# Sums of squares for two RMS norms: float32 squares added in pairs on VectorE before TensorE sums over the channels

## What was changed

Squares stay in float32, in pairs; VectorE adds the two halves of a pair (new stages QA for the input norm, OA for the output norm) into a bf16 tile, and the ones matmul runs once for each pair. Both norms share three pair buffers and four sum buffers. The plan is changed to place the additions, and the output projections of a few blocks are dealt out differently. The scratch given to the DMA descriptors of GpSimd goes from 8192 to 2048 bytes.

```diff
     def block(l, j, i, oms, pre, early=0):
         close = finishing.pop(0) if finishing else {}
-        put(("AC", l, j, i), *pre.get(0, ()))
+        put(("AC", l, j, i))
+        put_adds()
+        put(*pre.get(0, ()))
         put(("AH", l, j, i), *pooled)
-        put_sums(0)
+        put_sums()
         put(*close.get(1, ()), *pre.get(1, ()))
         put(("AZ", l, j, i), ("UH", l, j, i), *close.get(2, ()), *pre.get(2, ()))
...
         return [
-            {2: [q[0]], 4: [o[0], q[1]]},
-            {1: [o[1]], 2: [q[2]], 4: [o[2], q[3]]},
-            {1: [o[3]], 2: [("PF", l, 0, t)], 3: x[0:2], 4: x[2:4]},
+            {2: [q[0]], 3: [a[0]], 4: [q[1]]},
+            {0: [a[1]], 1: [o[0], o[1]], 2: [q[2]], 3: [a[2]], 4: [q[3]]},
+            {0: [a[3]], 1: [o[2], o[3]], 2: [("PF", l, 0, t)], 3: x[0:2], 4: x[2:4]},
             {1: x[4:5], 2: x[5:6], 3: x[6:8]},
         ]
...
     second = {
         1: [("PQ", 0, 0, 1), ("PQ", 0, 1, 1)],
-        2: [("PO", 0, 0, 1), ("PO", 0, 1, 1), ("PQ", 0, 2, 1), ("PQ", 0, 3, 1)],
-        3: [("PO", 0, 2, 1), ("PO", 0, 3, 1), ("PF", 0, 0, 1)],
+        2: [("QA", 0, 0, 1), ("QA", 0, 1, 1), ("PO", 0, 0, 1), ("PO", 0, 1, 1), ("PQ", 0, 2, 1), ("PQ", 0, 3, 1)],
+        3: [("QA", 0, 2, 1), ("QA", 0, 3, 1), ("PO", 0, 2, 1), ("PO", 0, 3, 1), ("PF", 0, 0, 1)],
...
-    nc = bass.Bass("TRN2", target_bir_lowering=False, dynamic_dma_scratch_size=8192)
+    nc = bass.Bass("TRN2", target_bir_lowering=False, dynamic_dma_scratch_size=2048)
...
-        sq_sb = [sb(f"sq{i}", [128, W], BF16) for i in range(NSQ)]
-        sqp_sb = [sb(f"sqp{i}", [128, W], BF16) for i in range(4)]
+        sq_sb = [sb(f"sq{i}", [128, 2, W], F32) for i in range(3)]
+        sum_sb = [sb(f"sum{i}", [128, W], BF16) for i in range(4)]
...
             # TensorE
-                        for k in (2 * b, 2 * b + 1):
-                            n = KC * (t - 1) + k + 1
-                            e.wait_ge(sqp_done, n)
-                            e.matmul(pre_bank[:, fi:W], lhsT=ones_sb[:], rhs=sqp_sb[n % 4][:, fi:], start=(k == 0),
-                                     stop=(k == KC - 1)).then_inc(sqp_summed, 1)
+                        pair = ("QA", l, b, i)
+                        e.wait_ge(sq_added, nSqAdd[pair])
+                        e.matmul(pre_bank[:, fi:W], lhsT=ones_sb[:], rhs=sum_of(pair)[:, fi:], start=(b == 0),
+                                 stop=(b == 3)).then_inc(pre_summed, 1)
...
             # VectorE
+                    if kind == "QA" or kind == "OA":
+                        n = nSqAdd[s]
+                        f = fi if kind == "QA" else fo
+                        e.wait_ge(sq_done, nSq[("PQ", l, b, i) if kind == "QA" else ("OM", l, 2 * b + 1, i)])
+                        if n > 4:
+                            e.wait_ge(*summed(list(nSqAdd)[n - 5]))
+                        e.tensor_tensor(out=sum_of(s)[:, f:], in0=squares_of(s)[:, 0, f:], in1=squares_of(s)[:, 1, f:],
+                                        op=ALU.add).then_inc(sq_added, 1)
```

More of the change, by code:

```diff
@@ L43, in plan_stages @@
     pooled = []
+    unadded = []
     unsummed = []
@@ L48, in put, with put_out, put_adds, put_sums @@
         order.extend(stages)
-    def put_sums(keep):
-        while len(unsummed) > keep:
-            put(("SM",) + unsummed.pop(0)[1:])
+    def put_out(*oms):
+        for s in oms:
+            put(s)
+            if s[2] % 2 == 1:
+                unadded.append(("OA", s[1], s[2] // 2, s[3]))
+    def put_adds():
+        put(*unadded)
+        unsummed.extend(unadded)
+        unadded.clear()
+    def put_sums():
+        put(*[("SM",) + s[1:] for s in unsummed])
+        unsummed.clear()
     def block(l, j, i, oms, pre, early=0):
         close = finishing.pop(0) if finishing else {}
-        put(("AC", l, j, i), *pre.get(0, ()))
+        ends = [(s[1], s[3]) for s in oms if s[2] == KC - 1]
+        put(("AC", l, j, i))
+        put_adds()
+        put(*pre.get(0, ()))
         put(("AH", l, j, i), *pooled)
         pooled.clear()
-        put_sums(0)
+        put_sums()
         put(*close.get(1, ()), *pre.get(1, ()))
         put(("AZ", l, j, i), ("UH", l, j, i), *close.get(2, ()), *pre.get(2, ()))
-        put(*oms[:early])
-        unsummed.extend(oms[:early])
-        put_sums(2)
+        put_out(*oms[:early])
         put(("AB", l, j, i), *close.get(3, ()), *pre.get(3, ()))
-        put_sums(0)
+        put_adds()
         oms = oms[early:]
         half = (len(oms) + 1) // 2
-        put(*oms[:half])
-        unsummed.extend(oms[:half])
+        put_out(*oms[:half])
         put(("BU", l, j, i))
         pooled.append(("BP", l, j, i))
-        put_sums(0)
-        put(*oms[half:])
-        unsummed.extend(oms[half:])
+        put_sums()
+        put_out(*oms[half:])
         put(*close.get(4, ()), *pre.get(4, ()))
-        for s in oms:
-            if s[2] == KC - 1:
-                finish(s[1], s[3])
+        if ends:
+            finish(*ends[0])
     def finish(l, i):
@@ L94, in norm_of @@
         q = [("PQ", l, h, t) for h in range(4)]
+        a = [("QA", l, h, t) for h in range(4)]
         o = [("PO", l, h, t) for h in range(4)]
@@ L107, in plan_stages @@
     for h in range(4):
-        put(("PQ", 0, h, 0), ("PO", 0, h, 0))
+        put(("PQ", 0, h, 0), ("QA", 0, h, 0), ("PO", 0, h, 0))
     put(("PF", 0, 0, 0), *[("XS", 0, k, 0) for k in range(KC)])
@@ L120, in plan_stages @@
         block(0, j, 0, [], second if j == 0 else third[2 * j - 4] if j > 1 else {})
-        block(0, j, 1, out[0:2] if j == NJ - 1 else [], third[2 * j - 3] if j > 1 else {})
+        block(0, j, 1, out[0:4] if j == NJ - 1 else [], third[2 * j - 3] if j > 1 else {})
     tiles = [(l, i) for l in range(DEPTH) for i in range(NT)]
@@ L128, in plan_stages @@
         if n == 2:
-            share = [out[2:8], oms[0:2], oms[2:5], oms[5:8]]
+            share = [out[4:8], oms[0:2], oms[2:4], oms[4:8]]
         for j in range(NJ):
-            block(l, j, i, share[j], pre[j], early=5 if n == 2 and j == 0 else 0)
+            block(l, j, i, share[j], pre[j], early=4 if n == 2 and j == 0 else 0)
             if n == NT - 1 and j > 0:
@@ L143, in plan_stages @@
     put(*pooled)
[L144 to L147, removed]
+    put_adds()
+    put_sums()
+    put(*first[2])
+    put_out(*out[0:2])
+    put(*first[3], *first[4])
+    put_adds()
+    put_out(*out[2:4])
+    put_sums()
+    put(*second[1], *second[3])
+    put_adds()
+    put_out(*out[4:6])
+    put_sums()
+    put(*second[4])
+    put_adds()
+    put_out(*out[6:8])
+    put_sums()
+    put_adds()
+    put_sums()
+    put(("OR", l, 0, i))
     put(*[("OX", l, m, i) for m in range(KC)])
@@ L176, in build_nc @@
     nXS = count("XS")
+    nQA = count("QA")
+    nOA = count("OA")
+    nSqAdd = count("QA", "OA")
+    pairs = [("QA",) + s[1:] if s[0] == "PQ" else ("OA", s[1], s[2] // 2, s[3])
+             for s in plan if s[0] == "PQ" or (s[0] == "OM" and s[2] % 2 == 0)]
+    nPair = {s: n + 1 for n, s in enumerate(pairs)}
+    squares = [s for s in plan if s[0] in ("PQ", "OM")]
+    nSq, n_squares = {}, 0
+    for s in squares:
+        n_squares += 2 if s[0] == "PQ" else 1
+        nSq[s] = n_squares
     nOM = count("OM")
-    nSM = count("SM")
     nOR = count("OR")
@@ L198, in build_nc @@
     nG = {s: n + 1 for n, s in enumerate(groups)}
-    NB, NOB, NSQ = 6, 12, 4
+    NB, NOB = 6, 12
     with contextlib.ExitStack() as es:
@@ L242, in build_nc @@
         group_done = sem("group_done")
-        sq_summed = sem("sq_summed")
-        sqp_summed = sem("sqp_summed")
+        post_summed = sem("post_summed")
+        pre_summed = sem("pre_summed")
         c_copied = sem("c_copied")
@@ L250, in build_nc @@
         sq_done = sem("sq_done")
-        sqp_done = sem("sqp_done")
+        sq_added = sem("sq_added")
         pre_ln = sem("pre_ln")
@@ L280, in first_out, with squares_of, sum_of, summed @@
             return HALO // 2 * (l + 1) if i == 0 else 0
+        def squares_of(pair):
+            return sq_sb[nPair[pair] % 3]
+        def sum_of(pair):
+            return sum_sb[nSqAdd[pair] % 4]
+        def summed(pair):
+            return (pre_summed, nQA[pair]) if pair[0] == "QA" else (post_summed, nOA[pair])
         def pc(c):
@@ L311, in drained @@
                 return yb_done, nB[u]
-            return sq_done, nOM[s]
+            return sq_done, nSq[s]
         def before(l, i, d):
@@ L419, in _ @@
                     elif kind == "SM":
[L420 to L425, removed]
+                        pair = ("OA", l, b, i)
+                        n = nOR[("OR", l, 0, i)]
+                        if b == 0 and n > 1:
+                            e.wait_ge(post_ln, n - 1)
+                        e.wait_ge(sq_added, nSqAdd[pair])
+                        e.matmul(post_bank[:, fo:W], lhsT=ones_sb[:], rhs=sum_of(pair)[:, fo:], start=(b == 0),
+                                 stop=(b == 3)).then_inc(post_summed, 1)
             @block.scalar
```

(21 more changed lines are left out.)

## What the kernel has to compute

```python
def rmsnorm(x, g):
    inv = lax.rsqrt(jnp.mean(xf * xf, axis=-1, keepdims=True) + RMS_EPS)
    return (xf * inv).astype(x.dtype) * g

for l in range(DEPTH):                       # DEPTH = 2
    hn = rmsnorm(x, pre_norm[l])
    proj = hn @ w_in[l]                      # 1024 -> 6 x 512: b, c, h, z_a, u, z_b
    y_a = b_a * causal_depthwise_conv3(c_a * h_a) * silu(z_a)
    y_b = multiscale_pool(u_b, w_pool[l], pool_scale[l]) * silu(z_b)   # windows 2, 4, 8, 16
    out = concat(y_a, y_b) @ w_out[l]        # 1024 -> 1024
    x = x + rmsnorm(out, post_norm[l])
```

## Where the time went without the edit

| what | value |
|---|---|
| time, median of 3 runs | 537.82 us (537.41 to 538.4) |
| profiled execution, its own time | 538.22 us |
| profiled execution, span of the slowest core | 536.6 us |
| TensorE (PE) busy | 493.6 us (92%) |
| VectorE (DVE) busy | 344.3 us (64%) |
| ScalarE (ACT) busy | 279.7 us (52%) |
| GpSimd (POOL) busy | 191.7 us (36%) |
| chain that ended last, share of PE | 85% |
| sums of squares on PE: L388 (PO), L424 (SM) | 80 and 80 matmuls |
| stretch 120 to 500 us: PE, DVE busy | 379.39 and 259.62 of 380 us |
| additions of GpSimd, L678, 76 of them | 93.0 us, 1239 ns each |

### One profiled run, no edit

How to read it: one execution, slowest core, us unless ns; L and a number is a source line. 1 busy time by engine, 2 the same in 40 slices (tenths; PEclk the granted TensorE clock), 3 DMA queues, 4 the chain that set the end, 5 groups by cost and what they waited for, 6 DMA issues and landing times.

```text
span 536.6 us, 10145 instructions; the slowest of 8 cores (534.3 to 536.6 us)
## 1 busy us (share of the span) xinstructions
PE 493.6 (92%) x2760; PEld 271.1 (51%) x2760; DVE 344.3 (64%) x520; ACT 279.7 (52%) x517; POOL 191.7 (36%) x290
## 2 busy tenths in 40 slices
PE   2569999799999999999999999999999999999880
PEld 0225555455555555555555555555555555555440
DVE  0354665842796758666766877676567758674467
ACT  3362345454755754656375665637464754643550
POOL 3311231211641642244155127315411643252073
PEclk9988999999999999999999999999999999999995
DMA  7999991000000000006946404000200210020033
GB/s 215 183 170 222 186 262 52 1 1 1 2 1 2 1 1 2 1 2 101 169 85 120 79 2 76 4 2 37 83 2 0 81 50 1 8 90 34 0 129 128
DMA packets 11127, 34.68 MB, mean 65 GB/s; under 512 B 1216, under 2 KB 6720, under 8 KB 9664
## 3 DMA queue, kind: packets, MB, share of 16 engines
q0 software_dynamic: 3728, 17.04, 19.0%
q1 hardware_dynamic: 7344, 16.98, 9.4%
HBM read 42.67 MB, written 8.39 MB: 95 GB/s over the span
## 4 chain that ended last, share of the span: by engine, by line
PE 85%; DVE 5%; issue 4%; ACT 3%; DMA 1%; DVEq 0%; ACTq 0%; SPq 0%
PE bank L373 58%; PE bank L416 21%; PE bank L388 3%; PE bank L424 3%; DVE s L571 2%; PE bank L406 1%; DMA x_sb<-xT 1%; DVE xs L525 1%; DVE ob L607 1%; ACT c L487 1%; DVE pb L578 1%; DVE c L547 0%; ACT L451 0%; ACT sqp L444 0%; ACT pn L451 0%
## 5 line engine op out<-in xcount | busy, mean ns | idle before, releaser
L373 PE MATMUL bank<-xs,win 128*128 128x416 bf16 (+2 forms) x1920 | 358.3, 340 | 9.6 <-DVE xs L525 9.3
L373 PEld LDWEIGHTS bank<-xs,win 128*128 128x128 bf16 x1920 | 188.6, 98 | 160.8 <-issue 16.2
L416 PE MATMUL bank<-y,wout 128*128 128x416 bf16 (+2 forms) x640 | 124.7, 340 | 1.0 <-DVE y L599 1.0
L669 POOL TENSOR_TENSOR y<-c,sz 128x416 bf16<-128x416 f32 (+2 forms) x40 | 46.5, 1162 | 183.5 <-DVE c L554 158.0
L678 POOL TENSOR_TENSOR x_sb<-x_sb,ob 128x416 f32<-128x416 f32 (+2 forms) x76 | 93.0, 1239 | 48.7 <-DVE ob L607 48.4
L482 ACT ACTIVATE sz<-bank 128x416 f32<-128x416 f32 (+2 forms) x80 | 41.1, 514 | 131.2 <-PE bank L373 130.2
L547 DVE SCALAR_TENSOR_TENSOR c<-ch,par_sb,c 128x416 f32<-128x416 f32 (+2 forms) x80 | 52.2, 652 | 70.0 <-ACT c L487 65.8
L416 PEld LDWEIGHTS bank<-y,wout 128*128 128x128 bf16 x640 | 62.9, 99 | 50.1 <-issue 3.2
L525 DVE SCALAR_TENSOR_TENSOR xs<-x_sb,par_sb,pn 128x416 bf16<-128x416 f32 (+1 forms) x80 | 62.9, 825 | 18.1 <-ACT pn L454 18.1
L495 ACT ACTIVATE ob<-bank 128x416 f32<-128x416 f32 (+2 forms) x80 | 40.7, 509 | 50.9 <-PE bank L416 50.2
L607 DVE SCALAR_TENSOR_TENSOR ob<-ob,par_sb,bl 128x416 f32<-128x416 f32 (+2 forms) x80 | 59.5, 778 | 11.1 <-ACT bl L509 11.1
(11 more groups left out here) (33 smaller groups left out, 244.2 us busy)
## 6 DMA issues: line engine op xcount, KB each, us to landing
x_sb<-xT SPq DMA_DIRECT2D x10, 832.0 KB, 14.8
win<-w_in POOLq DMA_DIRECT2D x7, 1024.0 KB, 13.9
oT<-x_sb SPq DMA_DIRECT2D x32, 208.0 KB, 2.0
wout<-w_out POOLq DMA_DIRECT2D x4, 1024.0 KB, 31.0
win<-w_in POOLq DMA_DIRECT2D x7, 512.0 KB, 17.5
win<-w_in POOLq DMA_DIRECT2D x6, 256.0 KB, 12.6
oT<-x_sb SPq DMA_DIRECT2D x8, 192.0 KB, 1.9
wpool<-w_pool POOLq DMA_DIRECT2D x1, 256.0 KB, 15.9
```

The source lines that it names most:

```text
L373: mm = e.matmul(b[:, f:W], lhsT=win_sb[j][:, q, k, :], rhs=xs_of(l, i)[:, k, f:], start=(k == 0), stop=(k == KC - 1))
L416: mm = e.matmul(bank[:, fo:W], lhsT=wout_sb[:, b, k, :], rhs=y_of(l, i)[:, k, fo:], start=(k == 0), stop=(k == KC - 1))
L669: e.tensor_tensor(out=y_of(l, i)[:, b, fo:], in0=c_sb[n % 2][:, fo:], in1=sz_sb[z % 3][:, fo:], op=ALU.mult).then_inc(ya_done, 1)
```

## On the chip

Change in run time: +11.1%.

The kernel after takes 597.74 us (median of 4 runs, 597.02 to 598.27), the kernel before 538.11 us in the same comparison: a ratio of 1.1109 with a 95% interval of 1.109 to 1.1128. It is slower by 11%. The profiled execution spans 596.7 us where that of before spans 536.6 us, so 60.1 us are to be explained. In some executions some of the cores show a lower granted clock and take longer; the medians and ratios leave such executions out, and the one run that is compared core by core leaves such cores out.

A forecast was written before the change was run, and what follows sets the result against it. TensorE was taken to bound the kernel. The terms summed as 537.8 - 13.1 (matmuls saved) + 19 (waits) + 5 (start) + 1 (tail) = 549.7 us; allowing for weaker collisions in some passes, it said 547 us, range 532 to 559.

The forecast's parts named there:

- TensorE bounds the kernel, and a wait put in front of it counts in full: From 120 to 500 us TensorE is busy 379.39 of 380 us, so removed matmuls and added waits both count in full.
- 80 matmuls removed are worth 14.1 us, of which 1 us lay in waits: 80 of 160 ones matmuls go, 0.18 us each: 14.1 us, about 1 us of it in waits of the start.
- The additions fit into VectorE's time; the trouble is where they stand, beside GpSimd: VectorE, 68% busy, could fit 80 additions; in blocks 1 and 2 they stand beside GpSimd's additions, directly before the sums.
- Beside GpSimd an operation takes 1.18 us: A VectorE operation beside GpSimd's additions takes 1.18 us, against 0.57 alone; the next projection starts at 376.2, not 375.1.
- Waits of 2.5 to 3 us a pass in seven passes, 19 us: TensorE's sums wait for VectorE's additions in blocks 1 and 2, 2.5 to 3 us a pass, some 19 us in all.
- The start loses 5 us: In the start, additions stand behind the taps ending at 30.12 and the second half follows the gate: second tile about 5 us later.
- The tail loses 1 us: In the tail, the last sums wait for additions that stand in line with scalings, which costs 1 us.
- It could be faster if the additions did not wait for GpSimd: Additions fit VectorE's gaps, only start and tail lose: 531 us, faster by 1.3%; chance of faster by over 0.2%: 0.27.
- the right sign: For the whole kernel, slower by over 0.2% was given a chance of 0.68.

## Review

### Why the prediction was wrong

The main cause of the measured loss: TensorE waits at the ones matmuls for the additions of squares, because on VectorE they and the operations ahead of them stand in line at the places where GpSimd's residual additions run, and there an addition takes 1.39 us (median) in place of 0.59 us; after the longer waits the granted clock falls for some microseconds (0.52 over the six after one of 3.92 us). The idle time before these matmuls rose from 13.3 to 62.2 us. Of the 60 us, 68 such additions put into the kernel before, without TensorE waiting for them, cost 8.4 us; moving only TensorE's sums behind later projections gave back 35 us; and without GpSimd's residual additions in either kernel the change costs 8.7 us, 6.9 of it in the start. Squares in bfloat16 in place of float32 gave back 13 to 17 us on the cores that can be compared, in one run, so the width of the squares has a share in the length of the additions.

Step by step:

- *TensorE bounds the kernel, and a wait put in front of it counts in full.* Right, and more than in full: the longer waits are followed by a lower granted clock, which costs again.
- *80 matmuls removed are worth 14.1 us, of which 1 us lay in waits.* The matmuls were removed, but what they were worth was not measured by itself. No run contradicts it.
- *The additions fit into VectorE's time; the trouble is where they stand, beside GpSimd.* Right in the main. With 68 such additions that nothing waited for, VectorE was busy 413 us, and the kernel took 546.1 us, 8.4 us more than without them, so the load is small but not free.
- *Beside GpSimd an operation takes 1.18 us.* Low. It was read from the tail, as the mean of a row of eight scalings. An addition of squares had a median of 1.39 us, some 0.8 us over the 0.55 to 0.59 us that it takes alone; in the row read, it begins 0.3 us into GpSimd's operation of 1.3 us, so the 0.8 us fit a wait for most of what is left of that operation. Two of them took 2.68 us, not 2.36.
- *Waits of 2.5 to 3 us a pass in seven passes, 19 us.* This is the step that failed: the waits came to twice the term. It counted two places in a pass, the starts of blocks 1 and 2, where the two additions stand beside GpSimd's residual additions, at 2.5 to 3 us for both. Between 60 and 560 us they were 38.8 us (28.5 us at the output norm's sums in 24 waits, 10.3 us at the input norm's in 13). At the start of block 1, the place that had been worked out, TensorE stood for 2.50 us (1.77 and 0.73) where the next projection had been put 1.1 us late. The end of the second addition was nearly right there, 3.74 us after the scalings began against 3.5 us; but TensorE came to it 1.45 us earlier than assumed, as an addition ahead of the pooling chain and the chain's first step took 1.38 us each beside GpSimd and put VectorE behind. Elsewhere a wait of 3.9 us had the addition at 0.58 us, behind two scalings of the output and two of x for the input norm, and the latter two took 1.38 us each beside GpSimd; that line was not walked through.
- *No term for the clock.* The second half of the miss. 16 matmuls after that wait took 5.68 us in place of 2.98 at a granted clock of 0.52. In all the mean clock fell from 0.980 to 0.950, worth, by estimate, 19 us by the clock and about 25 us by TensorE's busy time. A prediction that puts TensorE to waiting for microseconds has to carry it. Waits and clock together make the middle of the kernel 51.2 us longer, net of the matmuls saved; the prediction had 19 us less the 13 us saved.
- *The start loses 5 us.* Right in its mechanism, low in size: the second tile's first xs (the first scaling of x for its input norm) begins at 43.07 us, 7.4 us later than before. Its additions stand on VectorE behind the taps of the convolution and the gate, as was said, and TensorE stood for them for 7.2 us (4.68, 0.16, 1.33 and 1.00).
- *The tail loses 1 us.* 1.6 us by the two timelines; the last sums waited 3.2 us for their additions.
- *It could be faster if the additions did not wait for GpSimd.* With the residual additions left out of both kernels the change still lost 8.7 us, so even that way out was not open with this start.

The time forecast, 547 us, and the range up to 559 us had the right sign and less than a sixth of the loss. The waits for additions beside GpSimd were the right mechanism, but at half their size, and the clock, the second part of the loss, was left out.

### What to carry to other kernels

Work taken off the bounding engine and given to a less busy one pays only if the bounding engine does not come to wait for its result. Walk the line of the engine that gets the work in order, through everything that stands ahead of the new operation, with the durations that each has beside its neighbours at that very place, and put the consumer behind at least that much other work. Here putting 1.4 to 2.8 us of other matmuls in front of the sums was worth 35 us. When TensorE is made to stand for some microseconds, add the clock's price to the wait's.

### What the runs showed of the hardware

- An addition on VectorE with both inputs in SBUF has a median of 1.39 us where it runs beside GpSimd additions of 1.3 to 1.4 us; with GpSimd's cut to 8 columns the median is 0.587 us. Where the two engines have a queue each, they take turns: 2.68 us for two additions beside 2.53 us for two of GpSimd's. An operation of VectorE with one input in PSUM (ch, the conv product) took 0.59 us in the kernel before while a pair of GpSimd's additions ran, as long as without one. The Trainium skill, "SBUF — State Buffer", section "Who interferes with whom", says that a VectorE instruction with two SBUF inputs contends with a GpSimd instruction that reads SBUF, over a shared pair of ports that is an exclusive lock; the trace agrees, with 1.39 against 0.587 us.
- The collision of the two engines was harmless in the kernel before, where GpSimd's residual additions cost 2.7 us in all (one run without them) and TensorE was busy 379.39 of 380 us. It became dear when matmuls waited for the results of the colliding additions.
- A bfloat16 addition of 416 columns took 0.352 us at its shortest against 0.549 us in float32, but 1.17 against 1.39 us in the median beside GpSimd: what is added beside GpSimd, some 0.8 us, does not shrink with the operation.
- The granted clock was 1.00 for 380 us in the kernel before and dipped after waits of 2 to 4 us in the kernel after (0.52 over six microseconds after one of 3.92 us; 0.66 over the five after 2.12 and 0.80 us).
